# Token-stationary products in two column tiles, with norms, gates and merge token-major, in an encoder layer on 8 cores

## What was changed

All products hold tokens stationary and stream weights. The 64 own tokens sit in two column tiles, each of which takes one half of the output columns and the whole contraction, so `sum_parts` goes. Results are token-major: sums of squares per head are VectorE reductions, gates get their bias from a product with a small table of rows, the merge is done on 128 x 512 tiles, and what is needed feature-major is turned with transposes (`turn`). (Of the lines taken out, which the listing above has, only those that a new line replaces one for one are shown.) The ring has 6 buffers (12 gather buffers instead of 10), the order of the blocks is new, gates and out are cut by halves of the rows (a, b), and the final row sums go to two column tiles of one bank, added and stored in one piece.

```diff
+ORDER = """key value query gate0a mem_key gate0b mem_query pool gate1a mem_value gate1b gate2a gate2b
+    branch0 branch1 branch2 outa outb expert0 expert1 expert2 expert3""".split()
 L = {name: n for n, name in enumerate(ORDER)}
 LOADS = len(ORDER)
-RING = 5
+RING = 6
...
+    def halves(out, name, tokens, first, second, rows=KD, start=0, stop=None):
+        stop = rows if stop is None else stop
+        w = block_rows(mem, L[name], rows)
+        for k in range(start, stop):
+            for e, cols in enumerate((first, second)):
+                last = pe.matmul(out[e * T:(e + 1) * T], tokens(k), w[:, k, cols], start=(k == 0), stop=(k == rows - 1))
         last.then_inc(sem["blocks_used"], 1)
+    def own_product(name, out):
+        loaded(name)
+        halves(out, name, lambda k: mem["xs"][:, k, :], slice(0, QUART), slice(QUART, W))
+    def halo_product(name, whole, parts, half):
+        w = block_rows(mem, L[name])
+        if name == "key":
+            pe.wait_ge(sem["first_half"], 16)
         else:
+            loaded(name)
+        for k in range(KD):
+            if name == "key" and k == KD // 2:
+                loaded(name)
+            last = pe.matmul(whole[:], xnT[:, k, 0:P], w[:, k, :], start=(k == 0), stop=(k == KD - 1))
+        last.then_inc(sem[half], 1)
+        for k in range(KD):
+            for e in range(2):
+                last = pe.matmul(parts[e * T:(e + 1) * T, 0:QUART], xnT[:, k, P:HALO], w[:, k, e * QUART:(e + 1) * QUART],
+                                 start=(k == 0), stop=(k == KD - 1))
+        last.then_inc(sem["blocks_used"], 1)
+    def gate_product(b, part):
+        name = f"gate{b}{'ab'[part]}"
+        loaded(name)
+        w = block_rows(mem, L[name], KW)
+        for kk in range(KW):
+            for e in range(2):
+                last = pe.matmul(bank[7][e * T:(e + 1) * T, :], mem["xs"][:, KW * part + kk, :],
+                                 w[:, kk, e * HALF:(e + 1) * HALF], start=(part == 0 and kk == 0), stop=False)
+        last.then_inc(sem["blocks_used"], 1)
+        if part:
+            for e in range(2):
+                row = 2 * b + e
+                last = pe.matmul(bank[7][e * T:(e + 1) * T, :],
+                                 mem["gate_rows"][0:BIAS_ROWS, HALF + row * T:HALF + (row + 1) * T],
+                                 mem["gate_rows"][0:BIAS_ROWS, 0:HALF], start=False, stop=True)
+            last.then_inc(sem["gate_summed"], 1)
...
+    halo_product("key", bank[4], bank[5], "half_keys")
+    halo_product("value", bank[0], bank[1], "half_values")
+    pe.wait_ge(sem["xs_ready"], 1)
+    own_product("query", bank[6][:, 0:QUART])
...
+    pe.wait_ge(sem["k_normed"], 2)
     for m in range(4):
+        turn(bank[2][:, m * P:(m + 1) * P], mem["kn"][:, m * P:(m + 1) * P], "k_turned" if m == 3 else None)
+    for j in range(2):
+        turn(bank[3][:, j * P:(j + 1) * P], mem["kn"][:, W + j * P:W + (j + 1) * P], "k_turned" if j else None)
...
+    gate_product(0, 0)
...
+    def branch_product(b, out, tokens):
+        loaded(f"branch{b}")
+        halves(out, f"branch{b}", tokens, slice(0, HALF), slice(HALF, D), KW)
+    pe.wait_ge(sem["na_y"], 2)
+    branch_product(0, bank[6], lambda k: mem["na_y"][:, k, :])
+    pe.wait_ge(sem["pool_ys"], 1)
+    branch_product(1, bank[1], lambda k: mem["pool_ys"][:, k, :])
     pe.wait_ge(sem["xa_y"], 1)
+    branch_product(2, bank[0], lambda k: mem["xa_y"][:, k, :])
...
+    for n in range(2):
+        pe.wait_ge(sem["merged"], 3 + n)
+        for j in (2 * n, 2 * n + 1):
+            turn(bank[TURN_BANK[n]][:, j * P:(j + 1) * P], mem["merged"][:, j * P:(j + 1) * P], "m_turned" if j % 2 else None)
+    for e in range(2):
+        name = f"out{'ab'[e]}"
+        loaded(name)
+        w = block_rows(mem, L[name], KW)
+        for j in range(KW):
+            if e == 0 and j % 2 == 0:
+                pe.wait_ge(sem["mT_ready"], j // 2 + 1)
+            for c in range(2):
+                last = pe.matmul(bank[3][c * T:(c + 1) * T, :], mem["mT"][:, 2 * j + e, :], w[:, j, c * HALF:(c + 1) * HALF],
+                                 start=(e == 0 and j == 0), stop=(e == 1 and j == KW - 1))
+        last.then_inc(sem["blocks_used"], 1)
...
+    def expert_query(s):
+        if s >= 2:
+            pe.wait_ge(sem["scored"], s - 1)
+        name = f"expert{s}"
+        loaded(name)
+        w = block_rows(mem, L[name])
+        for j in range(KW):
+            if s == 0 and j % 2 == 0:
+                pe.wait_ge(sem["hgT_ready"], j // 2 + 1)
+            for half in range(2):
+                for e in range(2):
+                    last = pe.matmul(bank[s % 2][e * T:(e + 1) * T, 0:QUART], mem["hgT"][:, 2 * j + half, :],
+                                     w[:, half * KW + j, e * QUART:(e + 1) * QUART],
+                                     start=(j == 0 and half == 0), stop=(j == KW - 1 and half == 1))
+        last.then_inc(sem["blocks_used"], 1)
...
+    def residual_rows():
+        pe.wait_ge(sem["h_squared"], 1)
+        pe.matmul(bank[7][:, 0:1], mem["both_halves"], mem["h_ss"], start=True, stop=True).then_inc(sem["h_summed"], 1)
+        for half in range(2):
+            rows = slice(half * T, (half + 1) * T)
+            pe.matmul(bank[5 + half][:], mem["both_halves"][rows, :], mem["h"][rows, :],
+                      start=True, stop=True).then_inc(sem["h_doubled"], 1)
...
+    def expert_scores(s):
         pe.wait_ge(sem["query_copied"], s + 1)
+        for two in range(2):
+            turn(bank[s % 2][:, QUART + two * P:QUART + (two + 1) * P], mem["queries"][:, s % 2, two * P:(two + 1) * P],
+                 "query_turned" if two else None)
+        pe.wait_ge(sem["queryT_ready"], s + 1)
...
-            last = pe.matmul(bank[5 + half][0:T, :], mem["select"][:, j % NSEL, :],
+            last = pe.matmul(bank[7][half * T:(half + 1) * T, :], mem["select"][:, j % NSEL, :],
...
+    def sums_of_squares(dst, src, heads, name):
+        dve.tensor_reduce(dst, by_head(src, heads), AX_X, ALU.add).then_inc(sem[name], 1)
+    def normed(dst, src, rstd, heads, dim, name):
+        dve.tensor_tensor(by_head(dst, heads), by_head(src, heads), rstd.unsqueeze(2).to_broadcast([P, heads, dim]),
+                          ALU.mult).then_inc(sem[name], 1)
...
+    dve.wait_ge(sem["gates"], 2)
+    dve.wait_ge(*used(sem, "branch0"))
+    dve.tensor_tensor(merged, bank[6][:], gate[:, 0, :], ALU.mult).then_inc(sem["merged"], 1)
+    dve.wait_ge(*used(sem, "branch1"))
+    step(dve.tensor_tensor(tmp, bank[1][:], gate[:, 1, :], ALU.mult))
+    dve.wait_ge(sem["merged"], 1)
+    dve.tensor_tensor(merged, merged, tmp, ALU.add).then_inc(sem["merged"], 1)
     dve.wait_ge(sem["gates"], 3)
+    dve.wait_ge(*used(sem, "branch2"))
+    dve.wait_ge(sem["merged"], 2)
     for n in range(2):
+        cols = slice(n * QUART, (n + 1) * QUART)
+        step(dve.tensor_tensor(tmp[:, cols], bank[0][:, cols], gate[:, 2, cols], ALU.mult))
+        dve.tensor_tensor(merged[:, cols], merged[:, cols], tmp[:, cols], ALU.add).then_inc(sem["merged"], 1)
...
+    dve.wait_ge(sem["rows_used"], PICKS)
+    dve.tensor_tensor(mem["out"], mem["h"], bank[7][:], ALU.add).then_inc(sem["out_ready"], 1)
```

More of the change, by code:

```diff
@@ L30 @@
 CH = HALO // 2
+REST = HALO - P
 M = 256
@@ L43 @@
 HALF = 512
-ORDER = """key gate0 value gate1 query gate2 mem_query gate3 mem_key gate4 pool gate5
-    branch0 mem_value branch1 branch2 out0 out1 expert0 expert1 expert2 expert3""".split()
+QUART = 256
+ORDER = """key value query gate0a mem_key gate0b mem_query pool gate1a mem_value gate1b gate2a gate2b
+    branch0 branch1 branch2 outa outb expert0 expert1 expert2 expert3""".split()
 L = {name: n for n, name in enumerate(ORDER)}
 LOADS = len(ORDER)
-N_GATE, N_OUT = 6, 2
-RING = 5
+RING = 6
 BLOCK = KD * W
[L56 to L68, removed]
+MEM_BANKS = (0, 1, 4, 5)
+SCORE_BANK = (2, 3, 4, 5)
+TURN_BANK = (2, 4)
 BASE = 16640
@@ L125, in run_sync @@
     sp.dma_start(mem["ring"][:, 0, half:], io["w"][0][:, half:]).then_inc(sem["w_loaded"][0], 16)
-    weights("gate0")
+    weights("value")
     sp.dma_start(mem["mem"], io["mem"]).then_inc(sem["mem_loaded"], 16)
-    weights("value", "gate1")
+    weights("query")
     sp.dma_start(mem["bias"], io["bias"]).then_inc(sem["bias_loaded"], 16)
-    weights("query", "gate2")
+    weights("gate0a")
+    sp.dma_start(mem["gate_rows"][0:BIAS_ROWS], io["gate_rows"]).then_inc(sem["gate_rows_loaded"], 16)
+    weights("mem_key", "gate0b")
     sp.dma_start(mem["pool_w"], io["pool_w"]).then_inc(sem["pool_w_loaded"], 16)
+    weights("mem_query", "pool", "gate1a", "mem_value", "gate1b", "gate2a", "gate2b", "branch0", "branch1")
     sp.wait_ge(sem["pooled"], 4)
[L134 to L138, removed]
     sp.dma_start(mem["keysT"], io["keysT"]).then_inc(sem["keys_loaded"], 16)
-    sp.wait_ge(sem["na_mixed"], 1)
+    sp.wait_ge(*used(sem, "mem_value"))
+    sp.dma_start(mem["xo"], io["x_own"]).then_inc(sem["own_loaded"], 16)
```

(242 more changed lines are left out.)

547 lines of the change are left out of this document (222 added, 325 removed).

## What the kernel has to compute

```python
xn = rms_norm(h, mix_norm_g)
proj = xn @ w_in                      # 1024 -> 5632: q, k, v, pool, mem_query, 3 gates
q_na, k_na = rms_norm(q, na_q_g), rms_norm(k, na_k_g)      # per head of 64
y_na = neighbourhood_attention(q_na, k_na, v, rpb)         # window of 8 x 16
y_pool = multiscale_pool(pool, pool_w, pool_scale)
mem_n = rms_norm(mem, mem_norm_g)
y_xa = memory_attention(mem_query, mem_n, w_mem_kv, xa_q_g, xa_k_g)
gate = sigmoid(proj_gates + gate_b)
merged = (gate[0] * (y_na @ w_branch_na) + gate[1] * (y_pool @ w_branch_pool)
          + gate[2] * (y_xa @ w_branch_xa))
h = h + merged @ w_out
hn = rms_norm(h, ffn_norm_g)
q = hn @ peer_w_q                     # 8 heads x 2 x 128
s = q . sub_keys                      # two lists of 128 scores per head
# top 16 of each list, top 16 of their 256 sums -> expert ids, softmax g
h = h + sum(g * gelu(hn . u[id]) * v[id])                  # 128 rows of u and v per token
```

## Baseline

| what | value |
|---|---|
| time, median of 3 | 409.45 us (387.65 to 411.31) |
| profiled execution: time, span | 387.93 us, 386.1 us |
| mean granted TensorE clock, 8 cores | 0.942 to 0.964 |
| TensorE busy | 309.0 us, 80% of the span |
| VectorE busy | 181.6 us, 47% |
| ScalarE, GpSimd busy | 62.7 us, 106.0 us |
| bytes moved | 118.60 MB, mean 307 GB/s |
| chain of waits | TensorE 49%, DMA 39%, VectorE 6% |

### One profiled run, no edit

One profiled execution on the slowest core, in us unless ns is written; L12 is line 12 of the kernel. 1 busy time (PEld: TensorE's weight loads), 2 busy tenths in 40 slices (PEclk: granted clock), 3 DMA queues, 4 the chain that ended last, 5 costly groups with the idle time before them and its releaser, 6 DMA issues.

```text
span 386.1 us, 3747 instructions; the slowest of 8 cores (382.4 to 386.1 us)
## 1 busy us (share of the span) xinstructions
PE 309.0 (80%) x1420; PEld 172.9 (45%) x1420; DVE 181.6 (47%) x451; ACT 62.7 (16%) x153; POOL 106.0 (27%) x119
## 2 busy tenths in 40 slices
PE   5995999999999999999988666099562786557665
PEld 2864977877774477699932111022110221111111
DVE  2209123220912012239995456984559844544544
ACT  4031111002412410142020013010030100300000
POOL 0797000000000000017258443026431264443000
PEclk9896999999999999999999999769996799999999
DMA  7999999999995589926999999999999999999991
GB/s 211 324 319 340 339 329 326 343 331 321 321 320 219 217 273 300 358 107 202 307 379 311 335 346 341 350 333 337 347 334 338 330 345 338 339 319 348 349 326 35
DMA packets 13825, 118.60 MB, mean 307 GB/s; under 512 B 1552, under 2 KB 1552, under 8 KB 2320
## 3 DMA queue, kind: packets, MB, share of 16 engines
q0 software_dynamic: 9216, 67.11, 51.1%
q1 hardware_dynamic: 4592, 51.26, 40.3%
HBM read 118.10 MB, written 0.26 MB: 307 GB/s over the span
## 4 chain that ended last, share of the span: by engine, by line
PE 49%; DMA 39%; DVE 6%; issue 3%; SPq 1%; POOL 0%; ACT 0%; DVEq 0%; POOLq 0%
DMA ring<-in_uv,expert 32%; PE bank L168 13%; PE bank L181 8%; PE bank L463 8%; DMA ring<-in_w 7%; PE bank L311 4%; PE bank L371 4%; PE bank L261 3%; PE bank L192 3%; PE bank L405 2%; PE bank L199 1%; DVE eq L889 1%; DVE eq L885 1%; PE bank L353 1%; PE bank L394 0%
## 5 line engine op out<-in xcount | busy, mean ns | idle before, releaser
L463 PE MATMUL bank<-ring,select 128*64 128x512 f32 x256 | 124.1, 626 | 63.2 <-DVE select L957 63.2
L949 DVE CUSTOM_DVE_ANT_0 ring<-ring,hn 128x1024 f32<-128x1024 f32 x64 | 78.2, 1223 | 67.3 <-DMA ring<-in_uv,expert 67.2
L710 POOL DMA_INDIRECT ring<-in_uv,expert x64 | 79.9, 1248 | 102.0 <-PE bank L463 86.4
L463 PEld LDWEIGHTS bank<-ring,select 128*64 128x64 f32 x256 | 33.1, 142 | 153.6 <-DVE select L957 99.5
L644 ACT ACTIVATE gelu<-dot 128x1 f32<-128x1 f32 x64 | 12.9, 203 | 162.1 <-DVE dot L949 162.1
L684 POOL CAST early_number<-where 128x4 f32<-128x4 uint32 x1 | 0.2, 189 | 135.5 <-DVE early_first L914 135.5
L168 PE MATMUL bank<-hgT,ring 128*128 128x64 f32 x256 | 29.6, 276 | 0.1
L168 PEld LDWEIGHTS bank<-hgT,ring 128*128 128x128 f32 x256 | 29.0, 192 | 0.7 <-issue 0.5
L742 DVE TENSOR_TENSOR gate<-bank,consts 128x256 f32<-128x256 f32 x6 | 2.5, 424 | 45.9 <-PE bank L192 45.9
L181 PE MATMUL bank<-ring,xs 128*64 128x512 f32 x96 | 21.9, 599 | 0.0
L957 DVE TENSOR_SCALAR select<-consts,gelu,share 128x64 f32<-128x64 f32 x64 | 20.3, 317 | 1.3 <-ACT gelu L644 1.1
(11 more groups left out here) (165 smaller groups left out, 288.2 us busy)
## 6 DMA issues: line engine op xcount, KB each, us to landing
ring<-in_w SPq DMA_DIRECT2D x21, 2048.0 KB, 19.5
ring<-in_w SPq DMA_DIRECT2D x2, 1024.0 KB, 12.7
mem<-in_mem SPq DMA_DIRECT2D x1, 1024.0 KB, 22.2
keysT<-in_keysT SPq DMA_DIRECT2D x1, 1024.0 KB, 13.3
ring<-in_uv,expert POOLq DMA_INDIRECT x64, 22.9
xh<-in_xh SPq DMA_DIRECT2D x1, 768.0 KB, 5.7
consts<-in_consts SPq DMA_DIRECT2D x1, 516.0 KB, 7.9
ffn_row<-in_ffn_row SPq DMA_DIRECT2D x1, 512.0 KB, 15.1
```

The lines of the kernel that those rows point to most:

```text
L463: last = pe.matmul(bank[5 + half][0:T, :], mem["select"][:, j % NSEL, :], rows[:, D + half * HALF:D + (half + 1) * HALF], start=(j == 0), ...
L710: pool.indirect_dma_start(out=gather_buffer(mem, j), out_offset=None, in_=io["uv"], in_offset=bass.IndirectOffsetOnAxis(ap=mem["expert"][: ...
L949: dve.tensor_tensor_reduce(out=u, in0=u, in1=mem["hn"], scale=1.0, scalar=0.0, op0=ALU.mult, op1=ALU.add, accum_out=mem["dot"][:, j:j + 1] ...
```

## Forecast, written ahead of the run

Bytes were to bound the kernel once TensorE was shorter: a start of 4, loads 156, gathers 198, gap 4 and tail 7 made 369 us, plus 2 for execution time over span: 371, range 363 to 383.

## On the chip

Change in run time: -5.3%.

The changed kernel took 366.6 us in the median of 4 runs (365.85 to 387.31), against 398.55 us for the kernel before in 4 runs (386.11 to 411.31). The ratio is 0.947, with a 95% interval of 0.941 to 0.952: 5.3% faster. In some executions of every kernel here two or more cores hold a lower granted clock and take some 20 us more; the medians above hold such executions, the ratios and the times of the experiments leave them out, and the changed kernel with one load less had such cores in all its runs, so it is read by its other cores.

A forecast was written before the change was run, and what follows sets the result against it.

The forecast's parts named there:

- the holes: Slices 12, 13, 14, 17 and 18, ahead of the gathers: queues below 335 GB/s as the ring waits for TensorE, 19 us lost.
- the loads would set the end: Ahead of the gathers, after TensorE's part is shortened: loading sets the pace, so the time goes by bytes.
- eight blocks: Query, mem_query, pool, branch2 and four expert blocks on TensorE: about 3.7 us saved each, 30 us.
- the sums over two tiles: TensorE's sums over two tiles disappear, saving 12.0 us.
- 12 to 15 us given back: New turns, gate bias products and waits on VectorE and ScalarE cost perhaps 12 to 15 us of the saving.
- the first expert scores over 20 us sooner: Ahead of the gathers: TensorE's shorter part brings the expert scores over 20 us sooner.
- key and value: Key and value products on TensorE: shorten a little, no figure given.
- A gap in the queues at the first picks: Between loads and gathers, at the first picks: an allowance of 4 us.
- The loads: 51.26 MB ahead of the gathers at 328 GB/s: 156 us after a start of 4.
- The tail: After the last landing: 10 us becomes 7, as TensorE's 5.38 us backlog about halves with two column tiles.
- a falling clock: TensorE's clock falls in the pauses of the no-gain case, making the time 392 us instead of about 386.
- The case for no gain: TensorE waits at turns, norms and gates; first scores near 165 us, time about 386; chance of within 2% 0.18.

## Review

### Why the prediction was right, and which of its terms missed

**Main cause.** TensorE's program ahead of the expert scores became shorter, so the DMA queues stopped waiting for it. Before, they fell to between 107 and 273 GB/s in five slices of 9.65 us between 116 and 183 us; after, every slice from the second to the 38th moves at least 321. When the products of query, mem_query, pool, the branches and the expert blocks were each done twice, which leaves bytes, ring and order alone, TensorE was busy for 160.5 us ahead of the first expert scores (161.2 before the change, 136.3 after it), and the kernel took 387.0 us, 0.992 of the kernel before, with a slice of 0 GB/s: 17 of the 20.5 us gained were gone again.

**Where the limit was.** The prediction said that the holes, 19 us of queue time, lay where the ring waited for TensorE, and that after the change the loads would set the end. Right on both sides: with 2 MB less to load the kernel before took 0.999 of its time, while the cores of the changed kernel got 4.7 us faster, 1.2% of the kernel before; at the full rate those bytes are worth 6.

**How much shorter.** It expected 3.7 us less for each of eight blocks, 12 us less for the sums over two tiles, 12 to 15 us given back, and the first expert scores over 20 us sooner. A block went from 7.3 to between 3.45 and 3.67 us, and the first MAX8, the instruction that reads the first scores, from 170.26 to 145.35 us, 24.9 us sooner. The result is right, but the terms don't add up to it: three of the eight blocks run after the first scores, so for those the terms give 5 x 3.7 + 12 - 12 to 15, some 15 to 19 us, and not over 20. What made up for it had no figure in the sum: the products that summed the squares for the norms (4.9 us of TensorE before, none after) and key and value (24.5 to 22.3 us). So in this step the prediction had the right direction and cause, and in part luck with the size.

**The sum.** It came to 371 us and the kernel took 366.6 (range given: 363 to 383). Three terms were off:

- A gap in the queues at the first picks was put at 4 us. There was none: the first gather is issued at 148.61 us, when the last expert blocks are still being loaded, and the queues stay at 333 GB/s or more from 137 to 173 us.
- The loads were put at the 328 GB/s of the early slices before, 156 us. The changed kernel loaded at 337 (mean of slices 1 to 15), which makes 152. With the ring put back to 5 buffers the loads ran at 328 instead of 333 on one chip, and the kernel's ratio was 0.952 instead of 0.947. So the sixth buffer is likely about half of this term; the intervals of the ratios overlap, and what the new order of the blocks adds wasn't tried.
- The tail was put at 10 us before and 7 after. The 10 began at the second to last gather; from the last one it was 7.8 us, and it is 7.6 after. The prediction had TensorE's last 12 products halve, since the two halves of the output go to two column tiles. They took 5.36 us before and after (at the full clock 16 such products in two column tiles took 3.6 us ahead of the gathers, which would make 2.7 for 12), at a granted clock of 1.00 before and of 0.52 after, close to the lower of its two levels (2.4 and 1.2 GHz). TensorE had less to do in the gathers, and its granted clock from 250 to 350 us went from 0.90 to 0.57. With idle products added that held it there at 0.95, the last 12 products took 4.28 us and the stretch from the last dot to the end was 6.6 us instead of 7.6. The prediction had named a falling clock, but only as a part of its slower case.

The first two made the sum 8 us too long, the third made it 0.6 too short; of the 3 us that are left, 2 lie in slice 38 of the profiled core, where the last gathers moved 263 GB/s instead of 339 (the other cores moved 273 to 334 there).

**The case for no gain.** It had TensorE wait at each turn, norm and gate, with the first scores near 165 us. From 20 to 140 us TensorE was busy for 115.8 of 120 us, and no single wait on ScalarE or VectorE in that stretch was over 1.0 us, so the fillers between the stages were enough. Ahead of the first scores TensorE was idle for 9.1 us before and 9.0 after; they came at 145 us.

**What stays open.** With TensorE's time put back the kernel was still 0.8% faster than before, 3 us (0.1 to 1.5% by its interval). The sixth buffer explains perhaps 2 of them, the new order of the blocks may have a part. The tail's 0.2 us can't be told from noise.

### What to carry to other kernels

When both the queues and TensorE look full, read the GB/s row for holes and price them against the full rate: here 19 us of holes foretold a gain of 20.5, though the other terms of the sum missed by up to 4 us each. A shorter engine program pays until the holes are closed and not beyond; test it by leaving out one load, which gains nothing while the engine sets the pace (ratio 0.999) and most of the load's own time once bytes do (4.7 of 6 us). Don't count on half the time for halved products at the end of a phase in which the change also takes work away from the engine: here they took 5.36 us both times, as the granted clock fell from 1.00 to 0.52.

### What the runs showed of the hardware

- Half the work didn't mean half the time on TensorE here. In the gathers it was 69% busy at a granted clock of 0.90 before and 57% busy at 0.57 after (250 to 350 us), and its 256 row products took 124.1 us busy before and 108.3 after. With idle products between them it was 73% busy at 0.95.
- The lower clock cost the transfers nothing that can be seen: 337 GB/s before, 341 after and 336 with the clock kept, in the same 100 us.
- Products in 128x64 tiles and transposes in 128x128 follow each other in the changed kernel with no gap to be seen (the ends of matmuls are modelled in the profile, so a short one could hide): between 50 and 80 us TensorE was busy for 30.00 of 30 us.
